# FF1 with stationary weights: one 512-column product of high weights against two of 256 columns

## The edit

The product of high weights by 512 columns becomes two of 256 columns, by the high and by the low tokens, both summed in the first 256 columns of the bank. Each reloads the same stationary weights, since the four feature blocks are gone through between them. With the sum already complete in one half of the bank, VectorE's addition of the halves and the separate ReLU over `fsum` become one ReLU from the bank, and ScalarE waits on `fsum_done`.

```diff
             def square_sum(i, half):
-                act.wait_ge(fsum_ready, i * 2 + (half - 1))
+                act.wait_ge(fsum_done, i * 8 + (4 * half - 4))
                 nc.scalar.activation(hid[:, bass.ds(i * 8 + 4 * half, 4), :], fsum[:, half, :, :], ACT.Square)\
...
-            def add_halves(i, half):
+            def relu_half(i, half):
...
-                    b = bank[4 * half + f]
-                    nc.vector.tensor_reduce(fsum[:, half, f, :], b[:].rearrange("p (v t) -> p t v", v=2), AX.X, ALU.add)\
+                    nc.vector.tensor_scalar(fsum[:, half, f, :], bank[4 * half + f][:, 0:T], 0.0, None, ALU.max)\
                         .then_inc(fsum_done, 1)
-                dve.wait_ge(fsum_done, i * 8 + (4 * half - 4))
-                nc.vector.tensor_scalar(fsum[:, half, :, :], fsum[:, half, :, :], 0.0, None, ALU.max).then_inc(fsum_ready, 1)
...
                     for f in range(4):
-                        out = bank[4 * half + f]
+                        out = bank[4 * half + f][:, 0:T]
...
-                        nc.tensor.matmul(out[:].rearrange("p (v t) -> p v t", v=2), wh[:, slot, cols_f[f]], h2S[:, :, block, :],
-                                         start=(block == 0), stop=False)
+                        nc.tensor.matmul(out, wh[:, slot, cols_f[f]], h2T[0][:, block, :], start=(block == 0), stop=False)
                     for f in range(4):
-                        ins = nc.tensor.matmul(bank[4 * half + f][:, 0:T], wl[:, slot, cols_f[f]], h2T[0][:, block, :],
+                        out = bank[4 * half + f][:, 0:T]
+                        nc.tensor.matmul(out, wh[:, slot, cols_f[f]], h2T[1][:, block, :], start=False, stop=False)
+                    for f in range(4):
+                        out = bank[4 * half + f][:, 0:T]
+                        ins = nc.tensor.matmul(out, wl[:, slot, cols_f[f]], h2T[0][:, block, :],
                                                start=False, stop=(block == KT - 1))
```

More of the change, by code:

```diff
@@ L482, in block_program @@
         fsum_done = sem("fsum_done")
-        fsum_ready = sem("fsum_ready")
         hs_hi = sem("hs_hi")
@@ L1455, in _ @@
                 if k == 9:
-                    add_halves(1, 0)
+                    relu_half(1, 0)
             for i in range(2, N1):
@@ L1462, in _ @@
                     if k == 1:
-                        add_halves(i - 1, 1)
+                        relu_half(i - 1, 1)
                     if k == 9:
-                        add_halves(i, 0)
+                        relu_half(i, 0)
             def lo_2(g, j):
@@ L1477, in _ @@
                 if j == 1:
-                    add_halves(N1 - 1, 1)
+                    relu_half(N1 - 1, 1)
             with nc.vector.Fori(1, N2 // 8 - 1) as g:
```

## What the kernel has to compute

```python
D_MODEL = 2048
SEQ = 256
D_FF = 4 * D_MODEL

def sq_relu_mlp(h, w1, w2):
    return jnp.square(jax.nn.relu(h @ w1)) @ w2

    # in reference(), for the one layer
    h2 = modulate(rmsnorm(x, norm2_g[l]), sh2, sc2)
    x = x + g2 * sq_relu_mlp(h2, w1[l], w2[l])
```

## Baseline

| | before |
|---|---|
| median of 3 runs | 1505.6 us (1505.43 to 1505.68) |
| the profiled execution: its span | 1503.6 us |
| TensorE (PE) busy | 1474.7 us, 98% |
| weight loads (PEld) busy | 1217.3 us, 81% |
| VectorE (DVE) busy | 987.4 us, 66% |
| ScalarE (ACT) busy | 665.9 us, 44% |
| chain that ended last | PE 89%, of it L1841 14% and L1844 7% |

### One profiled run, no edit

One profiled execution on the slowest core, in us unless ns is written; L12 is line 12 of the kernel. 1 busy time (PEld: TensorE's weight loads), 2 busy tenths in 40 slices (PEclk: granted clock), 3 DMA queues, 4 the chain that ended last, 5 costly groups with the idle time before them and its releaser, 6 DMA issues.

```text
span 1503.6 us, 19475 instructions
## 1 busy us (share of the span) xinstructions
PE 1474.7 (98%) x7361; PEld 1217.3 (81%) x7361; DVE 987.4 (66%) x1152; ACT 665.9 (44%) x900; POOL 49.5 (3%) x33
## 2 busy tenths in 40 slices
PE   5999999999999999999999999999999999999997
PEld 2667888888888888888888888888888888888886
DVE  2455866767667678998777567878756454555456
ACT  3422443565544553334454434434444444444443
POOL 0000000101000000010100000000200000000000
PEclk9999999999999999999999999999999999999999
DMA  9997776664666669889764578788556555555552
GB/s 368 378 340 271 259 244 215 211 207 147 229 218 226 223 219 362 311 300 358 245 211 159 169 255 285 261 294 291 189 178 208 194 190 192 193 195 195 191 191 94
DMA packets 123180, 355.73 MB, mean 237 GB/s; under 512 B 11106, under 2 KB 12130, under 8 KB 122466
## 3 DMA queue, kind: packets, MB, share of 16 engines
q1 hardware_dynamic: 121492, 353.43, 68.7%
q10 hardware_dynamic: 1616, 1.31, 0.3%
HBM read 352.60 MB, written 2.10 MB: 236 GB/s over the span
## 4 chain that ended last, share of the span: by engine, by line
PE 89%; DVE 5%; issue 2%; ACT 2%; DMA 1%; ACTq 0%; POOL 0%; POOLq 0%; DVEq 0%
PE bank L1552 20%; PE bank L1554 20%; PE bank L1553 20%; PE bank L1841 14%; PE bank L1844 7%; PE bank L1711 2%; PE bank L1684 1%; DVE wl L1121 1%; ACT wh L696 1%; PE bank L1584 1%; PE bank L1674 1%; DMA ident<-in_identity 1%; DMA raw<-in_w_ada 1%; DVE acc L1152 1%; PE bank L1637 0%
## 5 line engine op out<-in xcount | busy, mean ns | idle before, releaser
L1121 DVE TENSOR_TENSOR wl<-raw,wh 128x1024 fp32r<-128x1024 f32 x451 | 557.0, 1247 | 370.6 <-ACT wh L696 369.1
L696 ACT ACTIVATE wh<-raw 128x1024 fp32r<-128x1024 f32 x452 | 472.9, 1059 | 476.8 <-PE bank L1554 281.3
L1841 PE MATMUL bank<-h2S,wh 128*128 128x512 f32 x896 | 244.9, 394 | 0.1
L1552 PE MATMUL bank<-wh,hT 128*128 128x512 f32 x512 | 206.4, 403 | 1.8 <-DVE wl L1121 1.0
L1554 PE MATMUL bank<-wh,hT 128*128 128x512 f32 x512 | 200.0, 391 | 0.0
L1553 PE MATMUL bank<-wl,hT 128*128 128x512 f32 x512 | 199.7, 390 | 0.0
L1554 PE MATMUL bank<-wh,hidS 128*128 128x512 f32 x496 | 193.0, 389 | 0.0
L1553 PE MATMUL bank<-wl,hidS 128*128 128x512 f32 x496 | 193.0, 389 | 0.0
L1552 PE MATMUL bank<-wh,hidS 128*128 128x512 f32 x496 | 192.9, 389 | 0.0
L1841 PEld LDWEIGHTS bank<-h2S,wh 128*128 128x128 f32 x896 | 153.2, 189 | 20.8 <-DVE hs L1399 0.5
L1152 DVE SCALAR_TENSOR_TENSOR acc<-raw,cc,acc 128x1024 f32<-128x1024 f32 x120 | 153.5, 1279 | 0.3 <-DMA raw<-in_w_ada 0.3
(11 more groups left out here) (222 smaller groups left out, 1594.6 us busy)
## 6 DMA issues: line engine op xcount, KB each, us to landing
raw<-in_w SPq DMA_DIRECT2D x256, 512.0 KB, 3.7
raw<-in_w_ada SPq DMA_DIRECT2D x192, 512.0 KB, 5.7
raw<-in_w_in SPq DMA_DIRECT2D x128, 512.0 KB, 4.7
raw<-in_w_attn_o SPq DMA_DIRECT2D x32, 512.0 KB, 6.1
raw<-in_w_out SPq DMA_DIRECT2D x32, 512.0 KB, 6.1
raw<-in_w_fourier SPq DMA_DIRECT2D x16, 512.0 KB, 6.3
xt<-in_x SPq DMA_DIRECT2D x2, 1024.0 KB, 6.1
ct<-in_ctx SPq DMA_DIRECT2D x2, 1024.0 KB, 10.5
```

The costliest lines, as they stand in the source:

```text
L696: nc.scalar.activation(slot, raw[:, s % RAW, :], ACT.Copy).then_inc(wh_done, 1)
L1121: nc.vector.tensor_tensor(lo, raw[:, s % RAW, :], hi.bitcast(F32), ALU.subtract)\
L1552: nc.tensor.matmul(bank[b][:], a_hi, w_hi, start=first, stop=False)
L1841: nc.tensor.matmul(out[:].rearrange("p (v t) -> p v t", v=2), wh[:, slot, cols_f[f]], h2S[:, :, block, :], start=(block == 0), stop=False)
```

## On the chip

Change in run time: +0.56%.

The changed kernel takes 1514.17 us (median of 4 runs, 1513.94 to 1514.88) against 1505.64 us beside it (1505.43 to 1507.08): ratio 1.0056, 95% interval 1.0045 to 1.0068. It is slower by 8.5 us, just above the range's end of 1513.

The account below looks back on a forecast made before the run. The prediction took TensorE's instruction pace to bound FF1: twelve narrow products at 0.117 us make 1.40 us a round, as before, with nothing gained from VectorE. It forecast 1506 us, range 1503 to 1513.

Parts of the forecast that it names:

- TensorE sets the pace of FF1, and VectorE's smaller work buys nothing: FF1 with stationary weights: TensorE idle only 0.1 us before wide and 0.0 before narrow products, so VectorE's savings gain nothing.
- A narrow product costs 0.47 / 4 = 0.117 us and a wide one 0.233, so two for one is even: FF1 round: eight products take 1.40 us, and twelve narrow ones at 0.117 us also 1.40, nothing gained or lost.
- What rounding hides: Error allowed for rounded start times in FF1: 0.005 us a round either way, about 1 us over 224 rounds.
- Four loads in a row go at 117 ns, so twelve will: FF1 weight loads, 12 per round for 8: they overlap, four in a row go every 0.117 us, twelve expected to.
- The other side: FF1 loads lose pace without wide products: 0.14 us each, 63 us more, 1568 us; slower by over 0.2% given 0.20.

## Review

### Why the prediction was wrong

The main cause: each product brings its own load of 128 weight columns and takes 13.3 ns on top of its columns at 2.4 GHz, whether it streams 512 or 256 of them, so the split pays the 13.3 ns twice. Among their own kind, products of 512 columns start every 226.7 ns (213.3 for the columns) and products of 256 every 120.0 ns (106.7 for the columns). Four products more in a round of FF1 (16 blocks of features, two halves, seven chunks: 224 rounds) are 4 x 13.3 = 53.2 ns. Of these 15.6 ns come back: wide and narrow products in turn, as before the change, took 1402.4 ns a round, where each among its own kind would take 1386.8. The rest is the 37.6 ns from 1402.4 to 1440.0, and over 224 rounds that is 8.4 of the 8.7 us that FF1 grew.

- *TensorE sets the pace of FF1, and VectorE's smaller work buys nothing.* Right. With the split alone, VectorE as before, the kernel took 1514.47 us against 1514.17 with the whole change.
- *A narrow product costs 0.47 / 4 = 0.117 us and a wide one 0.233, so two for one is even.* This is the step that failed: the price of a narrow product. The 0.47 was read from one group between starts rounded to 0.01 us, beside wide products. Over the stretch it was 474.4 ns for four, 118.6 each, and 480.0 once there were only narrow ones. Twelve at 118.6 ns are 1423 ns, so a longer stretch would already have shown 21 of the 37.6 ns; the other 17 came because the narrow products slowed to 120.0 when no wide ones stood between them.
- *What rounding hides is 0.005 us a round, about 1 us.* Too small. A group's 0.47 us is the difference of two starts, each rounded by up to 0.005, and it counts three times in the new round: up to 0.03 us a round, or 6.7 us, against the 8.5 us that the kernel lost. The sum itself dropped some of that: three groups of 0.47 are 1.41 us and not 1.40.
- *Four loads in a row go at 117 ns, so twelve will.* They went at 120. In the kernel before, the row of loads had 5 us in 40 without a load; after, it had none. Whether the narrow products owed their pace to that slack isn't shown.
- *The other side: loads cannot hold the pace without wide products between them, 0.14 us each, 1568 us.* Its outcome is what happened, at 120 and not at 140 ns: without wide products between them the narrow ones slowed. Taken with 120 ns, which 372 of the 896 gaps behind narrow products in the trace before already held, it would have said 1440 ns a round and 1514 us. Its 0.14 us was worked out from no row, and the range ended at 1513.

Two experiments show what the price goes with. With weights of 64 columns, where half of the hidden features of the last seven chunks are left out, narrow products alone went from 120.0 to 113.3 ns: 6.6 of the 13.3 ns were gone, so it is no fixed cost per product. That cut also halves the rows of PSUM that a product writes, and no run tells the two apart; that it is the load is argued. With the wide product split in 384 and 128 columns, the same columns and the same number of products, the kernel took 1554.6 us and not 1514: the product of 128 columns saved next to nothing, since eight short ones in a row averaged 115 ns. So columns plus 13.3 ns describes the pure streams of 256 and of 512 columns, and does not go on down to 128.

With weights of 64 columns the two forms also changed places: 1360 ns a round with narrow products alone (1496.9 us), 1373 with wide and narrow ones in turn (1499.7 us). The lower price alone doesn't explain that. At 6.6 ns on each product, wide and narrow in turn would take 1333 ns, an estimate from the 113.3, since no run has wide products alone with such weights; so alternation lost about 40 ns there, against 15.6 with full weights.

What stays open: why wide products in alternation with narrow ones take 232 ns, where they take 226.7 among themselves. It is the alternation: with all products of 512 columns it is gone, and with the tokens laid in one run of memory it stays. How the load and the stream make up the 13.3 ns inside TensorE isn't shown, nor whether two products behind one load would pay it once: in all of these kernels each product has a load of its own (8257 of each in the changed one).

### What to carry to other kernels

Where every product loads weights of 128 columns, stream as many columns per load as the bank takes: equal columns in more products are not equal time, even with TensorE shown busy throughout. Take the pace of a stream from the same mix and a long stretch of starts, not from one group in another mix; 3 ns on a product was half a per cent of this kernel. A row of weight loads without gaps does not settle which form is slower: it came with the loss here, but with weights of 64 columns the form with the full row (40.00 of 40 us, against 29.01) was the faster one.

### What the runs showed of the hardware

- Products of 512 columns with loads of 128 columns start every 226.7 ns, those of 256 every 120.0: both 13.3 ns above their columns at 2.4 GHz. The Trainium skill (TensorE: Matmul & The Clock Gate, Back-to-back issue gap) gives columns over 2.4 GHz plus 2.5 ns for products by themselves, an estimate by that page of 109 ns for 256, and says that in a stream of loads and products both set the spacing. With a load for each product the traces don't show the first figure (120.0). They agree with the second so far: narrower weights brought 120.0 down to 113.3.
- Mixing sizes costs: four wide and four narrow in turn take 1402.4 ns, where each among its own kind would make 1386.8.
- A load of 128 columns is on record as 188 to 192 ns, yet starts of loads follow every 111 ns where 128 moving columns are streamed behind 384, and every 120 ns in the changed kernel: loads overlap, and the record's length isn't the pace.
